# Rotary partners by a 32-partition VectorE shuffle instead of a TensorE permutation product

**Profile.** How to read it: one execution, slowest core, us unless ns; L and a number is a source line. 1 busy time by engine, 2 the same in 40 slices (tenths; PEclk the granted TensorE clock), 3 DMA queues, 4 the chain that set the end, 5 groups by cost and what they waited for, 6 DMA issues and landing times.

```text
span 1202.1 us, 14771 instructions
## 1 busy us (share of the span) xinstructions
PE 1095.6 (91%) x6307; PEld 499.4 (42%) x6307; DVE 303.3 (25%) x558; ACT 156.9 (13%) x260; POOL 23.2 (2%) x30
## 2 busy tenths in 40 slices
PE   4999999988999999999999988899999889999885
PEld 1777887644333343333333333333333333333332
DVE  4167654392112111111111111111111111111113
ACT  1201323042001011100110011001100110010001
POOL 0000400010000000000000000000000000000000
PEclk9999999988999999999999999999999999999998
DMA  9988739557999999999999999999999999999993
GB/s 371 347 299 314 268 114 379 220 226 306 380 430 426 427 429 427 427 429 429 429 429 429 428 428 428 430 428 429 429 429 427 429 428 430 427 429 429 430 427 152
DMA packets 55110, 461.86 MB, mean 384 GB/s; under 512 B 6558, under 2 KB 8222, under 8 KB 29354
## 3 DMA queue, kind: packets, MB, share of 16 engines
q1 hardware_dynamic: 50816, 458.24, 91.7%
q10 hardware_dynamic: 4266, 3.21, 0.9%
HBM read 460.39 MB, written 1.05 MB: 384 GB/s over the span
## 4 chain that ended last, share of the span: by engine, by line
DMA 48%; PE 48%; DVE 2%; ACT 1%; SPq 0%; issue 0%; DVEq 0%
DMA ring<-w_up 24%; PE bank L1255 23%; DMA ring<-w_gate 22%; PE bank L1091 9%; PE bank L1281 3%; PE bank L1240 3%; PE bank L1187 2%; DMA ring<-w_in 2%; PE bank L1173 2%; PE bank L1083 2%; PE bank L1275 1%; PE bank L1125 1%; PE bank L1141 1%; PE bank L1070 0%; PE bank L1262 0%; PE bank L1099 0%
## 5 line engine op out<-in xcount | busy, mean ns | idle before, releaser
L1255 PE MATMUL bank<-ring,feat_region 128*64 128x512 f32 x3040 | 676.8, 596 | 68.0 <-DMA ring<-w_up 44.2
L1255 PEld LDWEIGHTS bank<-ring,feat_region 128*64 128x64 f32 x3040 | 208.5, 137 | 511.1 <-issue 388.0
L1091 PE MATMUL bank<-feat_region,ring 128*128 128x256 f32 x512 | 115.1, 384 | 2.5 <-DMA ring<-w_in 2.5
L1091 PEld LDWEIGHTS bank<-feat_region,ring 128*128 128x128 f32 x512 | 98.0, 192 | 21.0 <-issue 5.3
L924 DVE TENSOR_TENSOR gate_region<-bank,row_region 128x512 f32<-128x512 f32 x32 | 22.1, 692 | 313.2 <-PE bank L1255 313.2
L907 DVE TENSOR_SCALAR gate_region<-bank 128x512 f32<-128x512 f32 x32 | 22.1, 692 | 235.9 <-PE bank L1262 235.9
L642 ACT ACTIVATE ln_tok<-bank 128x256 f32<-128x256 f32 x32 | 12.3, 385 | 515.0 <-PE bank L1247 515.0
L919 DVE TENSOR_SCALAR acc_region<-bank 128x512 f32<-128x512 f32 x32 | 22.1, 692 | 209.5 <-PE bank L1262 209.5
L1281 PE MATMUL bank<-gate_region,ln_tok 64*128 64x512 f32 x264 | 65.6, 615 | 0.8 <-DVE gate_region L924 0.8
L1240 PEld LDWEIGHTS bank<-row_region,gate_region 128*128 128x128 bf16 x1584 | 56.3, 118 | 20.4 <-issue 20.1
L1240 PE MATMUL bank<-row_region,gate_region 128*128 128x64 bf16 x1584 | 59.9, 199 | 0.0
(11 more groups left out here) (185 smaller groups left out, 501.7 us busy)
## 6 DMA issues: line engine op xcount, KB each, us to landing
ring<-w_gate SPq DMA_DIRECT2D x64, 2048.0 KB, 32.1
ring<-w_down SPq DMA_DIRECT2D x64, 2048.0 KB, 35.4
ring<-w_up SPq DMA_DIRECT2D x62, 2048.0 KB, 35.2
ring<-w_in SPq DMA_DIRECT2D x9, 2048.0 KB, 11.7
ring<-w_ada SPq DMA_DIRECT2D x8, 2048.0 KB, 13.6
ring<-w_ada SPq DMA_DIRECT2D x8, 1024.0 KB, 15.6
ring<-w_o SPq DMA_DIRECT2D x2, 2048.0 KB, 10.2
ring<-w_pool_out SPq DMA_DIRECT2D x1, 2048.0 KB, 9.7
```

Of the source, the lines that this page charges most:

```text
L1091: last = nc.tensor.matmul(dst[:, q * S:(q + 1) * S], w[:, k, f * P:(f + 1) * P], u_t[:, k, :], start=k == 0, stop=k == KT - 1)
L1255: last = nc.tensor.matmul(dst[hf * CAP:(hf + 1) * CAP, :], lhs(k0 + k), tiles[k][:, hf * HALF:(hf + 1) * HALF], start=first and k == 0, st ...
```

**Old kernel.**

| what | value |
|---|---|
| time, median of 3 | 1205.24 us (1203.68 to 1205.49) |
| the profiled execution: its own time, and its span | 1203.96 us, 1202.1 us |
| granted TensorE clock, mean | 0.99 of full speed |
| TensorE matmul busy | 1095.6 us (91%) |
| VectorE busy | 303.3 us (25%) |
| ScalarE busy | 156.9 us (13%) |
| moved by DMA | 461.86 MB, 384 GB/s over the span |
| chain that ended last | DMA 48%, PE 48%, DVE 2%, ACT 1% |

**Computes.**

```python
proj = u @ w_in[l]
xp, q, k, v, g_p, g_a = jnp.split(proj, splits, axis=-1)
q = partial_rotary(q.reshape(B, S, N_HEADS, HEAD_DIM), positions)
k = partial_rotary(k.reshape(B, S, N_HEADS, HEAD_DIM), positions)
# in partial_rotary, half = 8, ROT_DIM = 16:
x1, x2 = xf[..., :half], xf[..., half:ROT_DIM]
out = jnp.concatenate([x1 * cos - x2 * sin, x2 * cos + x1 * sin, xf[..., ROT_DIM:]], axis=-1)
```

**Modification.** The permutation leaves the table of constants and a column of signs enters it. The sine table is multiplied once by that column. Each rotation reads its partner through a shuffle of VectorE, which permutes partitions inside every group of 32, and then waits for ScalarE's copy of its job alone. TensorE's six partner products are gone.

```diff
+C_FREQ, C_EPS, C_DROP1, C_DROP2, C_ONE, C_TURN = 448, 449, 450, 451, 452, 453
+N_CONST = 454
+SWAP = [(p + ROT_DIM // 2) % ROT_DIM if p < ROT_DIM else p for p in range(32)]
...
+    c[:, C_TURN] = np.where(j < ROT_DIM // 2, -1.0, 1.0)
...
             def rotate(n):
                 dve.wait_ge(trig_ready, 2)
-                dve.wait_ge(partner_done, n + 1)
-                pair, part = qk[:, 2 * n:2 * n + 2, :], bank[2 + n % 2][:, :].rearrange("p (j t) -> p j t", j=2)
+                dve.wait_ge(job_read, n + 1)
+                pair = qk[:, 2 * n:2 * n + 2, :]
                 cos2, sin2 = (a.unsqueeze(1).to_broadcast([P, 2, S]) for a in (cos, sin))
-                step(nc.vector.tensor_tensor(rot_tmp, part, sin2, ALU.mult))
+                step(nc.vector.stream_shuffle(rot_tmp.rearrange("p j t -> p (j t)"),
+                                              pair.rearrange("p j t -> p (j t)"), SWAP))
+                step(nc.vector.tensor_tensor(rot_tmp, rot_tmp, sin2, ALU.mult))
                 step(nc.vector.tensor_tensor(pair, pair, cos2, ALU.mult))
                 step(nc.vector.tensor_tensor(pair, pair, rot_tmp, ALU.add), rotated)
+
+            dve.wait_ge(trig_ready, 2)
+            step(nc.vector.tensor_scalar(sin, sin, const[:, C_TURN:C_TURN + 1], None, ALU.mult))
...
-            def partner(n):
-                pe.wait_ge(job_read, n + 1)
-                if n >= 2:
-                    pe.wait_ge(rotated, n - 1)
-                nc.tensor.matmul(bank[2 + n % 2][:, :], const[:, C_PERM:C_PERM + P],
-                                 qk[:, 2 * n:2 * n + 2, :].rearrange("p j t -> p (j t)"),
-                                 start=True, stop=True).then_inc(partner_done, 1)
-
-            job(0)
-            for n in range(1, 7):
+            for n in range(7):
                 job(n)
-                partner(n - 1)
```

More of the change, by code:

```diff
@@ L68 @@
 RING = [6, 7, 2, 3, 4, 5, 0, 1]
[L71 to L74, removed]
+C_IDENT, C_TRI = 0, 128
+C_RANKS, C_EXPERTS, C_PICK, C_RCNT = 256, 320, 352, 384
+C_FREQ, C_EPS, C_DROP1, C_DROP2, C_ONE, C_TURN = 448, 449, 450, 451, 452, 453
+N_CONST = 454
+SWAP = [(p + ROT_DIM // 2) % ROT_DIM if p < ROT_DIM else p for p in range(32)]
 PADDED = NE + 2
@@ L90, in constants @@
     c[:, C_IDENT:C_IDENT + P] = np.eye(P)
[L91 to L96, removed]
     c[:, C_TRI:C_TRI + P] = p[:, None] < p[None, :]
@@ L311, in layer_kernel @@
         trig_ready = sem("trig_ready")
-        partner_done = sem("partner_done")
         rotated = sem("rotated")
```

**After the run.** Change in run time: -0.41%.

| | before | after |
|---|---|---|
| time, median | 1205.37 us (8 runs, 1203.49 to 1206.74) | 1200.32 us (8 runs, 1196.57 to 1201.81) |
| ratio to before | | 0.9959, 95% interval 0.995 to 0.9967 |
| span of the profiled execution | 1202.1 us | 1198.8 us |
| VectorE busy | 303.3 us | 308.1 us |
| granted TensorE clock, mean | 0.99 | 0.988 |

The change makes the kernel 0.41% faster, about 4.9 us. Single executions of one kernel lie some 5 us apart, so the ratio over many runs carries the result, and the 3.3 us between the two profiled spans does not.

What follows compares the result with a forecast made beforehand. The prediction took TensorE to bound the front and DMA to set the pace from 330 us. Removing 6 x 0.86 = 5.2 us from 1205.2 gave about 1200.1 us, range 1198.3 to 1202.2, with VectorE's added work largely absorbed.

Steps and rivals of the forecast that it cites:

- The main cause: Front, 33.30 to 200 us: TensorE is the bound; removing six partner products of 0.86 us takes 5.2 us off its chain.
- the sum of 1200.1 us: Whole kernel: 1205.2 - 5.2, about 1200.1 us; faster by over 0.2% was given 0.86.
- VectorE's added work: VectorE's rotations: six shuffles at an estimated 0.69 us and one small sine-table product, about 4.5 us in all.
- earlier starts: VectorE before the scores: shorter waits for partner products largely absorb the added work, leaving it ready by several microseconds.
- The way to the other side: VectorE's rotations: shuffles near 3 us add 18 us, scores wait, end near 1210 us; slower by over 0.2%: 0.05.
- How the gain reaches the end: Expert-weight stream: slots coming free 5.2 us earlier move the whole stream forward, so the gain lasts to the end.
- the hand-over: Expert weights: from 330 us DMA at 0.98 share sets the pace; between 200 and 330 us transfers wait for slots.

**Why the prediction was right, and where it was loose.**

**The main cause.** The prediction took TensorE for the bound at the front, with six permutation products of 0.86 us each on its chain of waits, and took 5.2 us off. That is what happened: without them six projection jobs run through in 43.39 us, and no wait took the products' place. The change measured 0.9959 of the time before, about 4.9 us, and in the profiled executions the expert stage starts at 272.37 us instead of 277.42, that is 5.05 us sooner. With six products of the same size put back on TensorE, read by nobody, and the shuffles kept, the ratio was 0.9993 (0.9984 to 1.0003). The gain is TensorE's time, to within that interval. That the sum of 1200.1 us lies only 0.2 us from the median of 1200.32 is chance, as the interval of the ratio is 2 us wide.

**VectorE's added work.** The prediction estimated a shuffle at 0.69 us, from another operation of that size, and 4.5 us in all with the sign product; the trace has 0.72 and, with the sign product of 0.35, 4.7. With shuffles and sign product left out the ratio was 0.9958 (0.9945 to 0.9971), the same as with them (0.9959), so they are free here, or cost at most some 2.7 us by the intervals of the two ratios; the work left out turned up in the trace as idle time of VectorE. The Trainium skill (VectorE: DVE Perf Modes, The perf-mode tier table) puts the shuffle and an fp32 `tensor_tensor` into the same tier; the trace agrees, 0.72 beside 0.69 us. The prediction said that earlier starts would largely absorb the added work. They did more: VectorE's idle time before the first score rose from 5.73 to 8.37 us, because the rotations no longer wait for a product that TensorE issues only behind a whole job of about 7 us. Those waits were 3.91, 4.51 and 4.47 us before, and there are none after.

**The way to the other side.** A shuffle of 3 us, 18 us in all, was said to end near 1210 us. With every shuffle issued five times, 18.3 us on top of the change's own work, the kernel took 1.003 of the time before (1.0019 to 1.004), some 1208.9 us. So the mechanism is real, but 18 us in all were priced too high. VectorE's work costs only beyond 8.4 us of idle time and another 2.9 us in which TensorE has its own work; at 18.3 us added TensorE waited 7.0 us. The wait had a price of its own that the prediction had no term for: behind 6.56 us of idle time the granted clock was 0.50, and the stretch with the next attention products took 4.68 us instead of 3.40.

**How the gain reaches the end.** The prediction said that DMA sets the pace from 330 us on, and that slots that come free sooner move the whole stream. The traces bear this out. The expert weights stream through a ring of eight buffers, the slots, and DMA runs short of work for the last time just ahead of the transfer that goes into a freed slot at 326.16 us before and 323.07 after. The spans end 875.9 and 875.7 us behind it, and 875.3 to 875.8 in the three other profiled kernels with an unaltered expert stage. But the hand-over was taken too sharply, because the queue of transfers into freed slots grows only slowly behind that moment. With six products put on TensorE in the third expert, 5.35 us of work at 337 us, the end of the profiled execution still came 1.9 us later, since DMA ran dry around 351 us. The chain of waits, which follows TensorE up to about 485 us, would have let all of it come back.

**What the prediction had no term for.** In the profiled pair only 3.3 of the 5.05 us are left at the end. The rows show TensorE's granted clock at 0.50 behind its idle time at the router, which picks the experts, and its return within the stretch from 276 to 278 us in both executions, so that the earlier start met the slow clock: 9.05 us instead of 7.09 for the first 32 matmuls. This is a matter of the single execution and not of the change: in the three other profiled kernels that keep the six products off the front the same matmuls took 7.09 us, and one of them, with the products in the third expert, has the very front of the changed kernel. The ratio over many runs, about 4.9 us, shows no such loss.

**What to carry to other kernels.**

Where one engine's chain fills a stage without a gap, every instruction taken off that chain is worth its whole gap in the chain, and work moved to an engine with idle time is free up to the idle time before the first operation that the busy engine waits for. Beyond that it can cost more than the wait: here the granted clock behind a wait of 6.56 us was 0.50, and the work that followed took 1.28 us longer. In front of a DMA-bound stage look for the last moment at which DMA stands short of work because no buffer is free: time gained ahead of it moves the end in full, and time lost on TensorE soon behind it came back here only in part, 1.9 of 5.35 us. When a profile pair differs by less or more than the many-run ratio, look at the granted clock before explaining the difference.

**What the runs showed of the hardware.**

The granted TensorE clock differs between executions of nearly the same program at two places where TensorE starts again after idle time, the first projection job and the experts, and a few microseconds hang on it. At the first job, in the stretch from 32 to 36 us, it was 1.00 in two of the profiled kernels, where the six jobs took 41.71 us, and 0.75 in the changed one, where they took 43.39. In the kernel with the products put back it was 0.52, and the first two jobs took 17.02 us in place of 15.77 before the change. At the experts the first 32 matmuls took 7.09 or 9.05 us. The eight runs of the changed kernel go the same way, from 1196.57 us at a mean granted clock of 0.992 to 1201.80 us at 0.985. That these steps make up the whole spread was not tested. The Trainium skill (TensorE: Matmul & The Clock Gate, Part 1: The HAM clock gate) says that the throttled clock is the default and activity releases it; the trace agrees, with 0.50 behind TensorE's idle time at the router and behind its wait of 6.56 us for VectorE when every shuffle ran five times, and 1.00 once the experts' matmuls run.
